# Last stage: the row sums one tile further ahead, the gathers ahead of the norm factor, the last tile by halves

## The diff under test

VectorE sums tile n+2 ahead of finishing tile n, where before it summed it behind. GpSimd asks for the gather of tile n+2 ahead of making the norm factor of tile n; before, it was that of tile n+1. The last tile's gate is opened, multiplied, added and stored in two halves of 512 columns, the first as soon as its own matmuls are done.

```diff
@@ -1698,6 +1698,7 @@
         h_copied = sem("h_copied")
         h_lowered = sem("h_lowered")
         gated = sem("gated")
+        last_half = sem("last_half")
         gate_opened = sem("gate_opened")
         finish_chain = sem("finish_chain")
         finished = sem("finished")
@@ -1763,13 +1764,17 @@
                       .then_inc(late_loaded[n - EARLY_PLE], 16)
 
                 load_late(EARLY_PLE)
-                for n in range(NT):
+                for n in range(NT - 1):
                     sp.wait_ge(finished, n + 1)
                     sp.dma_start(a["y"][n * P:n * P + P, :], yo[:, n % 2, :]).then_inc(out_stored[n % 2], 16)
                     if EARLY_PLE < n + 6 < NT:
                         load_late(n + 6)
+                for half in two:
+                    sp.wait_ge(finished, NT + half)
+                    sp.dma_start(a["y"][(NT - 1) * P:NT * P, 512 * half:512 * half + 512],
+                                 yo[:, (NT - 1) % 2, 512 * half:512 * half + 512]).then_inc(out_stored[(NT - 1) % 2], 16)
                 for u in two:
-                    sp.wait_ge(out_stored[u], 16 * ((NT + 1 - u) // 2))
+                    sp.wait_ge(out_stored[u], 16 * ((NT + 1 - u) // 2 + (u == (NT - 1) % 2)))
 
             @block.gpsimd
             def _(pool):
@@ -1817,9 +1822,10 @@
                     pool.tensor_tensor(rstd[:, n:n + 1], rstd[:, n:n + 1], counts["root"][:, :], ALU.pow).then_inc(scaled, 1)
 
                 gather_rows(0)
+                gather_rows(1)
                 for n in range(NT):
-                    if n + 1 < NT:
-                        gather_rows(n + 1)
+                    if n + 2 < NT:
+                        gather_rows(n + 2)
                     scale(n)
 
             @block.tensor
@@ -1911,6 +1917,8 @@
                                            start=(k == 0 and i == 0), stop=(k == KD - 1 and i == 2))
                     if half == 1:
                         mm.then_inc(gated, 1)
+                    elif n == NT - 1:
+                        mm.then_inc(last_half, 1)
 
                 pe.wait_ge(chosen, 1)
                 ranks = rank[:, 0:NT * NE].rearrange("p (n e) -> p n e", e=NE)
@@ -1999,6 +2007,15 @@
                     act.activation(gate_e[n % 2], gu[:, n % 2, :, :].rearrange("p a n -> p (a n)"), ACT.Sigmoid,
                                    scale=rstd[:, n:n + 1]).then_inc(gate_opened, 1)
 
+                def open_last():
+                    n = NT - 1
+                    act.wait_ge(scaled, n + 1)
+                    wait(act, finished, n - 1)
+                    for half in two:
+                        act.wait_ge(gated if half else last_half, n + 1 if half else 1)
+                        act.activation(gate_e[n % 2][:, 512 * half:512 * half + 512], gu[:, n % 2, half, :], ACT.Sigmoid,
+                                       scale=rstd[:, n:n + 1]).then_inc(gate_opened, 1)
+
                 act.wait_ge(gate_loaded, 16 * 3)
                 for u in two:
                     act.wait_ge(x_stored[u], 16 * ((NT + 1 - u) // 2))
@@ -2027,7 +2044,8 @@
                     if n + 1 < NT:
                         copy_rows(n + 1)
                         square(n + 1)
-                    open_gate(n)
+                        open_gate(n)
+                open_last()
 
             @block.vector
             def _(dve):
@@ -2087,6 +2105,18 @@
                     s.then(dve.tensor_tensor(yo[:, u, :], pq[:, n % 6, :], gate_e[u], ALU.mult))
                     dve.tensor_tensor(yo[:, u, :], yo[:, u, :], h[:, n, :], ALU.add).then_inc(finished, 1)
 
+                def finish_last():
+                    n = NT - 1
+                    u = n % 2
+                    s = Steps(dve, finish_chain, n)
+                    dve.wait_ge(late_loaded[n - EARLY_PLE], 16)
+                    wait(dve, out_stored[u], 16 * (n // 2))
+                    for half in two:
+                        some = slice(512 * half, 512 * half + 512)
+                        dve.wait_ge(gate_opened, n + half + 1)
+                        s.then(dve.tensor_tensor(yo[:, u, some], pq[:, n % 6, some], gate_e[u][:, some], ALU.mult))
+                        dve.tensor_tensor(yo[:, u, some], yo[:, u, some], h[:, n, some], ALU.add).then_inc(finished, 1)
+
                 s = Steps(dve, chain, 0)
                 t = s.then
                 bc = lambda x: x.unsqueeze(2).to_broadcast([P, NT, 4])
@@ -2186,11 +2216,13 @@
 
                 add(0)
                 lower(0)
-                for n in range(NT):
-                    if n + 1 < NT:
-                        add(n + 1)
-                        lower(n + 1)
+                add(1)
+                for n in range(NT - 1):
+                    lower(n + 1)
+                    if n + 2 < NT:
+                        add(n + 2)
                     finish(n)
+                finish_last()
 
 
 def program(nc, a, dram):
```

## The computation

```python
w = p_g * top_p / jnp.sum(top_p, axis=-1, keepdims=True)
...
y = hier_moe(rms_norm(h, norm_ffn).reshape(b * t, D_MODEL), ...)
h = h + y.reshape(b, t, D_MODEL).astype(h.dtype)
gate = jax.nn.sigmoid((rms_norm(h, norm_ple) @ w_ple_gate).astype(jnp.float32))
return h + ((p_i @ w_ple).astype(jnp.float32) * gate).astype(h.dtype)
```

## The kernel as it stood

| what | value |
|---|---|
| median of 3 runs | 1305.95 us (1301.92 to 1308.19) |
| the profiled execution's own time | 1307.36 us |
| its span | 1305.8 us |
| TensorE busy | 1217.2 us (93%) |
| VectorE busy | 609.9 us (47%) |
| ScalarE busy | 504.3 us (39%) |
| GpSimd busy | 114.4 us (9%) |
| last stage, first transpose to the end | about 1183 to 1305.8 us |

### One profiled run, no edit

How to read it: one execution, slowest core, us unless ns; L and a number is a source line. 1 busy time by engine, 2 the same in 40 slices (tenths; PEclk the granted TensorE clock), 3 DMA queues, 4 the chain that set the end, 5 groups by cost and what they waited for, 6 DMA issues and landing times. The chain is left out here.

```text
span 1305.8 us, 19682 instructions
## 1 busy us (share of the span) xinstructions
PE 1217.2 (93%) x7464; PEld 956.7 (73%) x7464; DVE 609.9 (47%) x1092; ACT 504.3 (39%) x1072; POOL 114.4 (9%) x198
## 2 busy tenths in 40 slices
PE   6999999999989999987888999789999999989997
PEld 4878888888656655655556888569999999956776
DVE  4734673310354555488776333553334333324443
ACT  5722222221455556567665343432222222113221
POOL 2000000000000000000008000021111111003210
PEclk9999999999999999989999999799999999989999
DMA  8623444414367466442448982297887888734431
GB/s 291 207 65 100 148 131 132 133 45 155 121 217 235 159 218 185 152 169 67 140 169 224 264 274 89 87 316 250 275 281 245 260 268 272 244 84 160 161 113 48
DMA packets 101822, 233.65 MB, mean 179 GB/s; under 512 B 23161, under 2 KB 50820, under 8 KB 95599
## 3 DMA queue, kind: packets, MB, share of 16 engines
q1 hardware_dynamic: 79055, 166.50, 37.9%
q0 software_dynamic: 16160, 53.50, 14.1%
q10 hardware_dynamic: 6528, 12.58, 3.7%
HBM read 174.70 MB, written 59.81 MB: 180 GB/s over the span
## 5 line engine op out<-in xcount | busy, mean ns | idle before, releaser
L1845 PE MATMUL moe_gu<-moe_xT,moe_room 128*128 128x208 f32 x1024 | 188.9, 344 | 0.6 <-ACT moe_xT L1959 0.6
L438 PE MATMUL zp<-w_low,x_high 128*128 128x512 f32 x432 | 175.2, 406 | 12.4 <-DVE w_low L586 9.7
L1845 PEld LDWEIGHTS moe_gu<-moe_xT,moe_room 128*128 128x128 f32 x1024 | 182.6, 193 | 2.5 <-ACT moe_xT L1959 0.8
L438 PE MATMUL zp<-w_high,x_high 128*128 128x512 f32 x432 | 171.4, 397 | 0.0
L438 PE MATMUL zp<-w_high,x_low 128*128 128x512 f32 x432 | 171.3, 396 | 0.0
L521 ACT ACTIVATE z<-zp,ssx 128x512 f32<-128x512 f32 x54 | 37.1, 687 | 204.3 <-PE zp L438 204.3
L1033 PE MATMUL heads_turn<-ident,heads_prob 128*128 128x128 f32 x596 | 88.5, 281 | 24.1 <-ACT heads_probT L1109 23.1
L438 PEld LDWEIGHTS zp<-w_low,x_high 128*128 128x128 f32 x432 | 81.8, 189 | 32.7 <-DVE x_low L581 11.9
L2057 DVE COPY moe_y<-moe_yp 104x512 f32<-104x512 f32 x64 | 44.2, 691 | 121.2 <-PE moe_yp L1857 121.2
L1109 ACT ACTIVATE heads_probT<-heads_turn 128x512 f32<-128x512 f32 (+1 forms) x131 | 69.7, 548 | 79.5 <-PE heads_turn L1033 79.3
L438 PEld LDWEIGHTS zp<-w_high,x_high 128*128 128x128 f32 x432 | 81.6, 189 | 19.5
(11 more groups left out here) (341 smaller groups left out, 2109.9 us busy)
## 6 DMA issues: line engine op xcount, KB each, us to landing
moe_room<-in_w_gu SPq DMA_DIRECT2D x16, 2048.0 KB
moe_room<-in_w_ed POOLq DMA_DIRECT2D x16, 1024.0 KB, 11.0
scratch_grouped<-z POOLq DMA_DIRECT2D x32, 416.0 KB, 26.6
scratch_grouped<-moe_y SPq DMA_DIRECT2D x16, 832.0 KB
h<-in_w_in ACTq DMA_DIRECT2D x24, 512.0 KB, 4.8
scratch_qkT<-ring SPq DMA_DIRECT2D x36, 256.0 KB, 2.6
heads_ckT<-in_cache_kT SPq DMA_DIRECT2D x9, 1024.0 KB, 5.1
heads_cv<-in_cache_v SPq DMA_DIRECT2D x9, 1024.0 KB, 4.9
```

Of the source, the lines that this page charges most:

```text
L438: mm = pe.matmul(zp[:, U % 3, :], xs[:, k, n * P:n * P + P], ws[g % 2][:, k, :], start=(k == 0 and i == 0), stop=(k == KD - 1 and i == 2))
L1845: mm = pe.matmul(gu[:, u, side, BS * f:BS * f + BS], wgu[u][:, k, DE * side + P * f:DE * side + P * f + P], xT[u][:, k, :], start=(k == 0 ...
```

## On the chip

Faster: a run takes 0.65% less time than it did.

| | before | after |
|---|---|---|
| median | 1306.01 us (6 runs, 1301.92 to 1308.19) | 1296.88 us (6 runs, 1293.21 to 1298.63) |
| ratio | | 0.9935, 95% interval 0.9915 to 0.9954 |
| span of the profiled execution | 1305.8 us | 1291.0 us |
| TensorE busy | 1217.2 us (93%) | 1211.3 us (94%) |
| GpSimd busy | 114.4 us (9%) | 127.0 us (10%) |

A forecast was written before the change was run, and what follows sets the result against it. The prediction took the last stage to be bound by a loop through TensorE, the sigmoid and VectorE, with TensorE alone setting the pace afterwards. Savings of 6.4 + 1.7 + 0.2 = 8.3 us take 1305.95 to 1297.6 us, range 1294.8 to 1301.3.

The forecast's parts named there:

- A loop through three engines sets the pace: Last stage: transposes, 24 matmuls, sigmoid and four VectorE instructions, two of them summing tile n+2, take 12.95 us a tile.
- TensorE's own pace, 12.0 us a tile, seven tiles, 6.4 us saved: Last stage without the sum in the loop: two halves of about 5.56 us plus transposes 0.88; 90.44 becomes about 84.0.
- The sum fits into VectorE's wait for the sigmoid: Last stage: tile n+2's sum moves into VectorE's wait for the sigmoid; VectorE has about 6.2 us of work a tile.
- The rows are there in time since they are asked for earlier: Gathered rows for the moved sum: needed some 5 us sooner, but asked for a tile earlier, so they should be there.
- The strongest way to the slower side: Early sums wait for rows, delaying `finish`: 2 us more a tile, about 1318 us; slower by over 0.5%, chance 0.03.
- Sigmoid, multiplication and addition by halves save 1.7 us: Behind the last matmul: 3.7 us on 1,024 columns until the store is issued becomes about 2.0 on 512.
- The store loses 0.2 us, being mostly not size: Last store, 3.1 us to the end and mostly not size, may lose 0.2 us.

## Looking back

### Why the prediction was right

The forecast was 1297.6 us, within 1294.8 to 1301.3; measured were 1296.88 us. The main cause of the gain is that VectorE no longer sums tile n+2 behind the finish of tile n, which waits for the sigmoid, but ahead of it. With this order alone, on the kernel before, seven tiles took 83.81 us in place of 90.44 and the kernel took 1297.57 us against 1305.91 (ratio 0.9951, 0.9918 to 0.9984).

- **A loop through three engines sets the pace: right.** The forecast read the chain of waits as 12.95 us of TensorE, sigmoid and four VectorE instructions, the last two of them the sum. With the sum out of it TensorE has no wait left in the stretch, and the chain is TensorE alone. Seven waits of TensorE for the sum, 5.3 us together, are gone. The rest of the 6.6 us is transposes that take 0.87 us in place of 1.09 where they no longer follow a wait.
- **TensorE's own pace, 12.0 us a tile, seven tiles, 6.4 us saved: right, a little low.** It is 11.97 us (0.87 of transposes, 11.10 of 48 matmuls), and 6.63 us are saved. The forecast had the 0.88 us for transposes from the one place in the trace before where nothing held them up; the 1.09 us of the other rows would have been too much by 0.2 us a tile.
- **The sum fits into VectorE's wait for the sigmoid: right.** VectorE is busy for 6.2 us of each 12, and still stands 2.8 us ahead of each finish.
- **The rows are there in time since they are asked for earlier: right that they are there, but the reason isn't needed.** The forecast had them needed some 5 us sooner. It is more, and it was fortunate that the rows had that much time to spare: before, the sum began 7.7 us behind the end of the low part, and now it begins at once. Even so, with the gathers asked for as before, only one of the sums that moved waited, 1.4 us, inside its slack. With the early gathers alone the kernel took 1304.47 us, a ratio of 0.9998 (0.9980 to 1.0016). The old order already asks for the rows early enough: in the kernel with the new order of sums alone two gathers stand at 1206.47 and 1207.79 us and their sum at 1215.25, 7.5 us behind the later one, and they take 5.1 us from issue to landing (the median of the 18). The strongest way to the slower side, early sums that wait for rows and cost 2 us a tile, had its mechanism in that single wait and no more.
- **Sigmoid, multiplication and addition by halves save 1.7 us: right in kind, slightly mis-sized, 1.53.** The first half was finished 3.2 us before the last matmul ended, as forecast. With the halves alone the time from the last matmul to the end fell from 6.8 us to 4.6, the store included. The forecast took 0.6 us for the sigmoid of 512 columns from a plain copy of that width. The sigmoid took 0.70. It reads its scale from a column of the norm factors, and the copy doesn't. The Trainium skill, "ScalarE: Activation LUTs", section "What ACT_TABLE_LOAD costs", gives 186 ns + 0.833 ns for each column and about 93 ns more for each operand of one value a partition. The estimate by that is 0.61 us for the copy and 0.71 us for this sigmoid, and the trace agrees (0.60, 0.70). The other 0.07 us are mostly the gaps of 0.02 to 0.03 us ahead of each of the three instructions, which the forecast's 2.0 us leaves out.
- **The store loses 0.2 us, being mostly not size: this is the term that was furthest off, 0.66.** The time from the last VectorE instruction to the end went from 3.10 to 2.44 us with half the bytes. When only the last store was made whole again it was 3.1 us. By these two sizes the estimate is that 1.8 of the 3.1 us don't go with the bytes, so most of it is fixed, but the bytes are worth three times what was forecast. The Trainium skill, "DMA: Bandwidth & Descriptors", section "Anatomy of one DMA — SWDGE (gpsimd) path", puts a transfer at about 2.0 us plus its bytes at 436 GB/s. By that the estimate is 0.6 us less for 256 KB less, and these runs agree, though their store is issued by another path than the one measured there.

The misses, 0.2 and 0.2 us too little in the pace and the last transposes, 0.2 too much in the sigmoid and VectorE, 0.5 too little in the store, add up to 9.0 us in place of 8.3. That is well within what the timings can tell apart: the interval of the ratio is 5 us wide.

### What to carry to other kernels

An engine that works in order should do what depends on nothing late ahead of what waits for another engine. Look for an idle stretch ahead of an instruction (here 5.3 us in each tile) and for work behind it that was ready before, then check that the next engine's wait ends on that work. The new floor is the other engine's own pace, read from a place in the trace where nothing held it up.

A tail behind the last matmul is worth halving when the first half can be done under the matmuls of the second: here it gave 2.2 us by the traces, 0.6 of them from a last store of half the size.

A companion edit that looks necessary (the earlier gathers) is worth trying alone. Here it changed nothing. With the sums in the old order the gathers can't run far ahead, as the row buffers are freed by the very sums they feed (GpSimd stood 9.5 us for one). With the sums moved, the rows were there in time without it.

### What the runs showed of the hardware

GpSimd's two small instructions that make the norm factor, one column each, took five and three times as long in the changed kernel, although they compute the same. By the timeline of the kernel after, they fall beside the sums, which now stand there:

```profile
1199.33 1.27 DVE L2083 SCALAR_TENSOR_TENSOR h<-moe_room,gates,h 128x1024 f32<-128x1024 f32 x1
1199.70 0.95 POOL L1821 TENSOR_SCALAR moe_rstd<-moe_ssq 128x1 f32<-128x1 f32 x1 [6.88 <-ACT moe_xT L2001]
1200.63 1.28 DVE L2085 SCALAR_TENSOR_TENSOR h<-moe_room,gates,h 128x1024 f32<-128x1024 f32 x1
1200.73 1.61 POOL L1822 TENSOR_TENSOR moe_rstd<-moe_rstd,root_counts 128x1 f32<-128x1 f32 x1
```

In the kernel before, where VectorE stood idle beside them:

```profile
1206.48 0.19 POOL L1816 TENSOR_SCALAR moe_rstd<-moe_ssq 128x1 f32<-128x1 f32 x1 [9.70 <-ACT moe_xT L1993]
1206.75 0.55 POOL L1817 TENSOR_TENSOR moe_rstd<-moe_rstd,root_counts 128x1 f32<-128x1 f32 x1
```

The first of the changed kernel ends 0.05 us behind L2083 and the second 0.43 us behind L2085, as if each had stood until VectorE's instruction was over. VectorE's own instructions aren't longer for it (1.27 and 1.28 us). The 1.8 us a tile over seven tiles account for GpSimd's 12.6 us more of busy time.

The kernel after has nine such pairs. Eight lie beside a sum and are long; beside the last there is no sum, and it is short:

```profile
1271.54 0.19 POOL L1821 TENSOR_SCALAR moe_rstd<-moe_ssq 128x1 f32<-128x1 f32 x1 [9.34 <-ACT moe_xT L2001]
1271.81 0.55 POOL L1822 TENSOR_TENSOR moe_rstd<-moe_rstd,root_counts 128x1 f32<-128x1 f32 x1
```

In the kernel before it is the other way round: the first pair, at 1185.23 us, lies beside a sum and takes 0.95 and 1.64 us, and the other eight are short. In the kernel with the order of sums alone changed, the second pair is short (0.19 and 0.56 us at 1191.68) because the sum beside it was still waiting for its rows. The Trainium skill, "SBUF — State Buffer", section "Who interferes with whom", says that a VectorE instruction with two inputs in SBUF contends with a GpSimd instruction that reads SBUF, and these rows agree. So the pairs are long where a sum runs beside them and short where none does, in each of these kernels. By what mechanism they are held up no run here shows.

It cost nothing in this kernel: the norm factor is ready at 1202.34 us and the sigmoid starts at 1203.48, when its product is done. But the slack went from 2.9 us (1207.30 to 1210.25 before) to 1.1. By these numbers, as an estimate, a tile whose second half of matmuls ended over 1.1 us sooner would have met it.
